# One encoder block in a new program: shared projection loop, gated branch inside attention, joined output stage, experts by token lists

**Profiler page.** The page is one execution under the profiler, slowest core; times in us unless marked ns, Lnnn a source line. Parts: engine busy times, 40 slices in busy tenths (PEclk is TensorE's granted clock), DMA queues, the critical chain, the costliest instruction groups (busy, mean ns, idle before and its releaser), DMA issues.

```text
span 1582.6 us, 20276 instructions; the slowest of 8 cores (1537.9 to 1582.6 us)
## 1 busy us (share of the span) xinstructions
PE 905.8 (57%) x5205; PEld 445.5 (28%) x5205; DVE 621.9 (39%) x963; ACT 684.6 (43%) x1503; POOL 373.2 (24%) x459
## 2 busy tenths in 40 slices
PE   0000244554999898989952198882770877677400
PEld 0000122332222222234410024440330755465300
DVE  0300434553344444421167594321673322222254
ACT  0300546664898998942254474321331322322200
POOL 4000035555300000000099873220223000000152
PEclk9999987875999999999955555556895888989755
DMA  2399479970999999994000003028114999999598
GB/s 46 85 164 171 134 85 114 107 94 1 131 109 109 108 112 109 111 108 72 1 1 0 0 2 54 1 77 274 54 54 125 315 322 318 329 324 336 186 317 286
DMA packets 52409, 211.61 MB, mean 134 GB/s; under 512 B 11586, under 2 KB 13412, under 8 KB 46660
## 3 DMA queue, kind: packets, MB, share of 16 engines
q0 software_dynamic: 16912, 82.46, 36.7%
q1 hardware_dynamic: 35380, 127.82, 27.5%
HBM read 212.83 MB, written 105.05 MB: 201 GB/s over the span
## 4 chain that ended last, share of the span: by engine, by line
PE 34%; DMA 24%; issue 11%; POOL 10%; ACT 7%; SPq 7%; DVE 7%; DVEq 0%; ACTq 0%; POOLq 0%; another core or an unknown queue 0%
PE pb L437 32%; DMA y_rows<-yv 11%; SPq L410 7%; DMA yt<-y_rows,posY 4%; POOL pr L422 4%; DMA gcol<-q_norm_gain 2%; DMA xt<-x 2%; PE pb L441 2%; DMA gqkr<-q_norm_gain 2%; POOL rg L422 2%; POOL Sst L446 2%; ACT pbuf L414 1%; DMA rbias<-b_router_expert 1%; POOL kdT L422 1%; DVE hb L433 1%
## 5 line engine op out<-in xcount | busy, mean ns | idle before, releaser
L414 ACT ACTIVATE pbuf<-pb 128x512 bf16<-128x512 f32 x512 | 260.4, 596 | 31.5 <-PE pb L437 30.7
L437 PE MATMUL pb<-pbuf,vA 128*128 128x512 bf16 x512 | 193.4, 378 | 27.6 <-ACT pbuf L414 18.8
L437 PE MATMUL pb<-qhT,khT 96*128 96x512 bf16 x512 | 185.0, 382 | 1.5 <-ACT khT L414 1.5
L717 DVE RECIPROCAL rcb<-pb 64x512 f32<-64x512 f32 x32 | 107.4, 3355 | 164.9 <-PE pb L437 164.9
L441 PE MATMUL pb<-ident,hb 128*128 128x128 bf16 x256 | 28.1, 275 | 194.1 <-DVE hb L433 111.1
L437 PE MATMUL pb<-wsl,hid 128*96 128x512 bf16 x256 | 72.5, 406 | 67.2 <-ACT yv L414 66.0
L1018 POOL DMA_INDIRECT yt<-y_rows,posY x32 | 36.6, 1143 | 309.8 <-issue 286.3
L437 PEld LDWEIGHTS pb<-pbuf,vA 128*128 128x128 bf16 x512 | 49.0, 96 | 211.3 <-issue 211.2
L437 PE MATMUL pb<-xT,wsl 128*128 128x192 bf16 x1024 | 108.0, 273 | 0.0
L437 PEld LDWEIGHTS pb<-xT,wsl 128*128 128x128 bf16 x1024 | 102.0, 111 | 10.6 <-issue 3.9
L446 DVE COPY yv<-pb 96x512 f32<-96x512 f32 x64 | 43.9, 687 | 99.3 <-DMA y_rows<-yv 51.7
(11 more groups left out here) (173 smaller groups left out, 1745.8 us busy)
## 6 DMA issues: line engine op xcount, KB each, us to landing
w_bf<-w_exp POOLq DMA_DIRECT2D x32, 1536.0 KB, 117.4
wsl<-w_bf SPq DMA_DIRECT2D x32, 1536.0 KB, 18.0
y_rows<-yv SPq DMA_DIRECT2D x32, 768.0 KB, 13.2
h_rows<-pad SPq DMA_DIRECT2D x2, 6144.0 KB, 83.7
hs<-h_rows SPq DMA_DIRECT2D x32, 384.0 KB, 18.8
xt<-x SPq DMA_DIRECT2D x16, 512.0 KB, 4.6
X<-x SPq DMA_DIRECT2D x16, 512.0 KB, 27.0
out<-X SPq DMA_DIRECT2D x16, 512.0 KB, 9.6
```

The lines of the kernel that those rows point to most:

```text
L414: return op("act", lambda e: e.activation(out=out, in_=in_, func=func, **kw), reads=reads, writes=writes, n=fsz(out))
L437: return op("pe", lambda e: e.matmul(out, lhsT=lhsT, rhs=rhs, start=start, stop=stop), reads=reads, writes=writes, n=fsz(rhs) * (4 if rhs. ...
L717: op("dve", lambda e, vrows=vrows, srows=srows, ob=ob: e.reciprocal(out=rcb[vrows, :], in_=P[ob][srows, :]), reads=[PN[ob]], writes=["rcb" ...
```

**Timings so far.**

| what | value |
|---|---|
| time before, median of 3 runs | 1575.44 us (1575.05 to 1584.25) |
| profiled execution, span of the slowest core | 1582.6 us (other cores from 1537.9) |
| TensorE matmul busy | 905.8 us (57%) |
| ScalarE busy | 684.6 us (43%) |
| VectorE busy | 621.9 us (39%) |
| GpSimd busy | 373.2 us (24%) |
| mean granted TensorE clock of that core | 0.808 |
| HBM read / written | 212.8 MB / 105.1 MB |

**Computes.**

```python
h = rms_norm(x, norm1_gain)
g_q, g_k, g_v, g_gate, g_lr_f, g_lr_b, m_q_a, m_kv_a, m_k_rope = jnp.split(h @ w_in, split_idx, axis=-1)   # 1984 columns
# group A, GLA: S_t = diag(exp(g_t)) S_{t-1} + k_t v_t^T,  o_t = q_t S_t, in chunks of 64
o_fwd = gla_chunked(q, k, v, g_f, False)
o_bwd = flip(gla_chunked(flip(q), flip(k), flip(v), flip(g_b), True))
o_gla = rms_norm(o_fwd + o_bwd, gla_out_gain) * silu(g_gate)
# group B, MLA
mq = rms_norm(rms_norm(m_q_a, mla_q_gain) @ mla_w_qb, q_norm_gain)      # 8 heads x 96
mkv = rms_norm(m_kv_a, mla_kv_gain) @ mla_w_kvb                         # 8 heads x (64 + 64)
mk = rms_norm(concat(mk_nope, m_k_rope), k_norm_gain)                   # then rotary on 32 of 96
p = softmax(q k^T * 96 ** -0.5);  o = p v
x = x + concat(gla_out, mla_out) @ w_out
# experts
h = rms_norm(x, norm2_gain)
g_idx = argmax(h @ w_router_group + b);  top 2 of the 8 experts of that group
hid = silu(h @ w_gate[e]) * (h @ w_up[e]) * gate                        # 1024 -> 256
out = x + sum_e hid @ w_down[e]                                         # 256 -> 1024
```

**Modification.**

- Barriers are gone. Every buffer is registered with its address range, and the first use of a new one waits for the operations of those that lay there. The scheduler's model has other durations, and semaphore waits are reduced to the last producer of each engine. Weights arrive repacked by the host so that each partition's part is contiguous.
- One projection loop: per 128-token tile, norm, transposes, and all 1984 columns of the input projection, with the softmax branch's second projections. The gate's sigmoid is built from Exp and Ln; the gate goes to DRAM.
- Attention: scores of two key tiles (2 x 512 queries) share one Exp of 1024 elements. In the product with the values the probabilities are now the stationary operand (128 keys x 128 queries) and the values, with one column of ones, the moving one (65 columns). GLA's 16 decay blocks and its 31 scan steps are issued between the attention groups.
- Output stage: GLA outputs, gating, output projection, second norm, router, lists, in one loop over the tiles. Row and its gate are scattered as (token, gate) pairs of 8 bytes into per-expert lists.
- Experts: 160 places each (128 and 32, the 32s of four experts computed together). Inputs are gathered from the normed rows by the list, results are scaled by the gate and added into `out` in DRAM by indirect DMAs with `compute_op=ALU.add`; those of the same place among four ("lane") wait for each other. 21 experts' weights are staged through DRAM in quarters during projections and attention, 11 are cast straight into SBUF (3 during attention, 8 in the output stage).

```diff
+        for o in self.ranged:
+            if o.lo < t.hi and t.lo < o.hi and (t.grp is None or t.grp != o.grp):
+                o.dead = True
+                if o.w is not None:
+                    t.r.append(o.w)
+                t.r.extend(o.r)
...
+        NDIR = 11
+        pieces = [(i, q) for i in range(NDIR, NE) for q in range(4)]
+        piece_i = [0]
+        def stage(n, after):
+            for _ in range(n):
+                if piece_i[0] >= len(pieces):
+                    return
+                i, q = pieces[piece_i[0]]
+                piece_i[0] += 1
+                e_ = ORDER[i]
+                r0 = e_ * 128 + q * 32
+                dma("pool", wbf[r0:r0 + 32, :], bass.AP(wexp_d, r0 * 6144, [[6144, 32], [1, 6144]]),
+                    writes=["wbf%d_%d" % (e_, q)], nbytes=32 * 6144 * 6, after=after)
...
+        def st_S3(t):
...
+            cp("act", TMf[:, t, 512:1024], P[2], ["P2"], ["qk%d" % t])
+            for kc in range(8):
+                mm(P[3], hT[i][:, kc, :], wv_v[:, kc // 2, kc % 2, :], kc == 0, kc == 7, ["hT" + sI, "wv%d" % (kc // 2)], ["P3"])
+            cp("dve", TMb[:, t, 2048:2560], P[3], ["P3"], ["vt%d" % t])
+            for kc in range(8):
+                mm(P[2], hT[i][:, kc, :], wg_v[:, kc // 2, kc % 2, :], kc == 0, kc == 7, ["hT" + sI, "wg%d" % (kc // 2)], ["P2"])
+            act(ge[:, :], P[2], AF.Exp, ["P2"], ["ge"], scale=-1.0)
+            act(ge[:, :], ge[:, :], AF.Ln, ["ge"], ["ge"], bias=1.0)
+            act(ge[:, :], ge[:, :], AF.Exp, ["ge"], ["ge"], scale=-1.0)
+            sgb = mxs(15, 512)
+            tt("dve", sgb, P[2], ge[:, :], ALU.mult, ["P2", "ge"], ["sg0"])
+            dma("sp", sgd[t * 128:(t + 1) * 128, :], sgb, reads=["sg0"], writes=["sgd%d" % t], nbytes=128 * 1024)
...
+            def s1():
+                mm(P[bk], waug[rows, dh * 128:(dh + 1) * 128], lrT[rows, hs], True, True, ["waug", "lrT"], [PN[bk]])
+                act(G[:, :], P[bk], AF.Exp, [PN[bk]], ["dG" + sI], scale=-1.0)
+                act(G[:, :], G[:, :], AF.Ln, ["dG" + sI], ["dG" + sI], bias=1.0)
+                op("dve", lambda e: e.tensor_tensor_scan(out=F[:, :], data0=smask[:, :], data1=G[:, :], initial=0.0,
+                                                         op0=ALU.mult, op1=ALU.add),
+                   reads=["smask", "dG" + sI], writes=["dF" + sI], n=1430)
...
+                sg_ = -1.0 / 16 if d_ == 0 else 1.0 / 16
+                act(E[:, :], Dt[:, :], AF.Exp, ["dD" + sI], ["dE" + sI], scale=sg_)
+                act(Dt[:, :], Dt[:, :], AF.Exp, ["dD" + sI], ["dD" + sI], scale=-sg_)
+            def s3():
+                t0 = blk * 4
+                for k_, src, sn in ((0, E, "dE" + sI), (1, Dt, "dD" + sI)):
+                    ix = dh * 2 + k_
+                    base = TMf[:, t0:t0 + 4, 512 + (k_ * 2 + hp) * 128:512 + (k_ * 2 + hp + 1) * 128]
+                    tt("pool", TMb[:, t0:t0 + 4, ix * 128:(ix + 1) * 128], base, src[:, :].rearrange("p (t n) -> p t n", t=4),
+                       ALU.mult, ["qk%d" % (t0 + j) for j in range(4)] + [sn], ["pr%d_%d" % (t0 + j, ix) for j in range(4)])
...
+        for k in range(16):
+            d_, r_ = divmod(k, 8)
+            hp, blk = divmod(r_, 4)
+            s1, s2, s3 = decay(d_, hp, blk)
+            g0 = 8 + k * 8
+            bgs.setdefault(g0, []).append(s1)
+            bgs.setdefault(g0 + 4, []).append(s2)
+            bgs.setdefault(g0 + 6, []).append(s3)
+        bgs.setdefault(8 * 17, []).append(scan_g)
+        for s in range(31):
+            g0 = 8 * 17 + 2 + int(s * 3.4)
+            if s % 2 == 0:
+                bgs.setdefault(g0, []).append(lambda s=s: scan_tr(s))
+            bgs.setdefault(g0 + 1, []).append(lambda s=s: scan_step(s))
...
+        def att_S(g):
+            u, j = divmod(g, 8)
+            h, qg = divmod(u, 4)
+            b = g % 2
+            for a in range(2):
+                kt = 2 * j + a
+                Sops[h].append(mm(P[2 * b + a], QKb[0:96, h, 1, kt * 128:(kt + 1) * 128], QKb[0:96, h, 0, qg * 512:(qg + 1) * 512],
+                                  True, True, ["kT%d" % kt] + ["qT%d" % (qg * 4 + s) for s in range(4)], [PN[2 * b + a]]))
+            exps[g] = act(pbuf[g % 3][:, :, :, :].rearrange("p a s n -> p (a s n)"), PP[b][:, :], AF.Exp,
+                          [PN[2 * b], PN[2 * b + 1]], ["pbuf%d" % (g % 3)], scale=scl_att)
+        def att_PV(g):
+            u, j = divmod(g, 8)
+            h, qg = divmod(u, 4)
+            ob = 4 + u % 2
+            O = P[ob][:, 0:264].rearrange("p (s d) -> p s d", s=4)
+            for a in range(2):
+                kt = 2 * j + a
+                for s in range(4):
+                    mm(O[:, s, 0:65], pbuf[g % 3][:, a, s, :], vA[:, kt, h, 0:65], kt == 0 and s == 0, kt == 15 and s == 3,
+                       ["pbuf%d" % (g % 3), "vA%d" % kt], [PN[ob]], skip=True)
+            if j == 7:
+                rn = "rcp%d" % (u % 2)
+                recip(rcp[u % 2][:, :], O[:, :, 64], [PN[ob]], [rn])
...
+        def edirect(u):
+            for s, hd in ((0, 1), (1, 2), (2, 4)):
+                for j in range(3):
+                    if u == 4 * (hd + 1) + j:
+                        load_direct(s, j, Sops[hd] + Sops[hd - 1] + [exps[8 * u]])
+            if u == 29:
+                dma("pool", wo[:, :, :], wout_d.ap().rearrange("p (c n) -> p c n", c=8), writes=["wo"], nbytes=128 * 8192 * 4,
+                    after=Sops[4] + Sops[5] + Sops[6])
+        for g in range(NG + 2):
+            if g < NG:
+                att_S(g)
+            for f in bgs.get(g, []):
+                f()
+            if g >= 2:
+                att_PV(g - 2)
+            if g < NG and g % 4 == 1 and g < 8 * 28:
+                stage(1, [exps[g]])
+            if g < NG and g % 8 == 2:
+                edirect(g // 8)
+        while piece_i[0] < len(pieces):
+            stage(1, [exps[NG - 1]])
...
+            X = xr[t % 3]
+            tt("dve", X[:, :], X[:, :], PP[2][:, :], ALU.add, [xn, "P4", "P5"], [xn])
+            final_ops.append(dma("sp", out_d[t * 128:(t + 1) * 128, :], X[:, :], reads=[xn], writes=["x1d%d" % t], nbytes=524288))
+            sq_, rs_ = "stx0_%d" % i, "stx1_%d" % i
+            act(sqj[:, :], X[:, :], AF.Square, [xn], ["sqj", sq_], accum_out=stx[0][i][:, :])
+            rsqrt_act(stx[1][i][:, :], stx[0][i][:, :], D, [sq_], [rs_])
+            stt(hb2[i][:, :], X[:, :], stx[1][i][:, :], g2[:, :], ALU.mult, ALU.mult, [xn, rs_, "g2"], ["hz%d" % i])
+            dma("sp", h2d[t * 128:(t + 1) * 128, :], hb2[i][:, :], reads=["hz%d" % i], writes=["h2d%d" % t], nbytes=262144)
...
+                t = 4 * q + j
                 for k in range(2):
+                    idma(ltd[:, :], posA[:, q, k, j:j + 1], lid[:, t, k, :], None, ["posI%d" % q, "lid%d" % q, "lpre0", "lpre1"],
+                         ["ls_%d_%d" % (t, k)], 4096)
...
+        for t in range(3):
+            o_load(t)
+        for step in range(NT + 3):
+            if step < NT:
+                O1(step)
+            if 0 <= step - 1 < NT:
+                O3(step - 1)
+            if 0 <= step - 2 < NT:
+                O4(step - 2)
+                if step + 1 < NT:
+                    o_load(step + 1)
+                if step % 2 == 1:
+                    for j in range(3):
+                        load_direct(3 + (step - 2) // 2, j)
+            if step < NT:
+                O2(step)
+            t = step - 3
+            if 0 <= t < NT:
+                O5(t)
+                if t % 4 == 3:
+                    route(t // 4)
...
+        def gath(i):
             e_ = ORDER[i]
+            idma(gx[i % NGX][:, :], None, h2d[:, :], lt[:, e_, 0:1], ["lt"] + h2n, ["gx%d" % (i % NGX)], 262144,
+                 bounds_check=S_LEN - 1, oob_is_err=False)
+        def gathx(qd):
+            idma(gxx[qd % 2][:, :], None, h2d[:, :], ltx[:, qd, 0:1], ["ltx"] + h2n, ["gxx%d" % (qd % 2)], 65536,
+                 bounds_check=S_LEN - 1, oob_is_err=False)
...
+        def scat(dst_idx, src, names, wnames):
+            o = idma(out_d[:, :], dst_idx, src, None, names, wnames, 1048576, compute_op=ALU.add)
+            final_ops.append(o)
+            return o
+        y_ops = []
 
         def m_D(i):
             e_ = ORDER[i]
+            qd, l_ = divmod(i, 4)
+            s_ = i % NDIR
             wv = wsl[s_][:, 4096:6144].rearrange("p (c n) -> p c n", c=2)
+            for ch in range(2):
+                for fh in range(2):
+                    mm(P[6 + ch], hid[qd % 2][:, l_, fh, 0:CM], wv[:, fh, ch * 512:(ch + 1) * 512], fh == 0, fh == 1,
+                       ["hd%d_%d" % (qd % 2, l_), "ws%d_2" % s_], [PN[6 + ch]])
+            y_, yn = yv[i % 3], "yv%d" % (i % 3)
+            if i % 2:
+                act(y_[:, :], PP[3][:, :], AF.Copy, ["P6", "P7", "lt"], [yn], scale=ltF[:, e_, 1:2])
+            else:
+                ts("dve", y_[:, :], PP[3][:, :], ltF[:, e_, 1:2], None, ALU.mult, None, ["P6", "P7", "lt"], [yn])
```

(87 more changed lines are left out.)

1671 lines of the change are left out of this document (791 added, 880 removed).

**Outcome.** The kernel now needs 30.3% less time.

The new kernel takes 1102.92 us, median of 4 runs (1093.45 to 1110.96), against 1576.08 us before (1575.05 to 1584.25): ratio 0.697, 95% interval 0.692 to 0.702. The profiled execution spans 1096.2 us on core 2; the other seven cores end between 1046 and 1063 us.

A forecast was written before the change was run, and what follows sets the result against it. It saw five successive stretches, each with its own limit: latency, ScalarE, GLA standing alone, output projection and routing, then DMA in the experts. 1582.6 - 115 + 30 - 341 - 96 gave 1060 us; predicted 1070, range 970 to 1210.

The forecast's parts named there:

- a way to 1650 us: Strongest opposite case: chained scatter-adds, spilling casts and half-clock attention products make the four stages 400, 500, 300 and 450 us.
- 25 us of loading: Start of the single projection loop: loading before its steps takes about 25 us, within 280 us for the block.
- 18 steps of 14 us: Projection loop: ScalarE and VectorE near 10 us of work each per step; with loading 280 us, minus 115.
- paired Exps for 270 us: Attention: 256 Exps of 1024 elements, at 1053 ns each, take 270 us instead of about 300.
- decays for 38: Attention: the decay's 64 activations of 512 elements add 38 us, within 325 us for the block, plus 30.
- waits of 17: Attention: waits add some 17 us to the Exps and decays, within 325 us for the block.
- about 300: Attention before the change: time in us taken for its Exps of 512 elements, at 596 ns each.
- four short products for one: Attention: PE does four short products in place of one; no time of its own given, block 325 us.
- 19 steps of 10 us: Joined output loop: 190 us with eight experts' casts beside it, while GLA's 417 us and 114 us go; minus 341.
- 265 us, minus 96: Experts: no buffered rows or final gather, but waiting scatter-adds with 20 MB of read-modify-write; 265 us, list loading inside.

**Why the prediction was right, and where its terms were not.**

The forecast was 1070 us (970 to 1210) and clearly faster; measured were 1102.92 us, 0.697 of before. Its sum gave 1060 for four blocks; by the windows of the profiled run:

| block | forecast | measured | off |
|---|---|---|---|
| start and projections | 280 us | 222 | -58 |
| attention with GLA's decays and scan | 325 | 301 | -24 |
| output stage | 190 | 204 | +14 |
| experts with lists and tail | 265 | 369 | +104 |
| sum | 1060 | 1096 | +36 |

The direction was right, and so was the mechanism ahead of the experts: stages that left every engine idle for a large part were joined and overlapped. The closeness of the total is in good part luck: blocks that came out 82 us shorter stand against blocks that came out 118 us longer. The forecast had also a way to 1650 us: scatter-adds that chain at 50 us and more per four experts, weight casts that spill over, and short products in attention at half the clock. Only the first came part of the way, with 291 / 8 = 36 us per four experts beside 265 / 8 = 33 in the sum; the output stage with its casts took 204 us, and the clock in attention was 0.96.

**The main cause of the outcome.** The kernel before ran five stretches one after the other, and in four of them no engine was busy for even 0.67 of the time; the new one overlaps them. 271 of the 486 us between the profiled runs come from the start and the projections (493 to 222 us, with TensorE busy for 202 us before and 171 now, so that mostly waiting went), 229 from GLA's remainder with the output projection and routing (433 to 204 us), while attention stayed at 301 against 295 us. The part that a run isolates is GLA under attention: with its decays and scan held back until attention had ended, and nothing else changed, attention took 273 us and GLA then stood alone for 160 us at a clock of 0.52, and the kernel took 1240.4 us, 0.782 of before instead of 0.697. The overlap is worth about 135 us by these ratios, which go by the slowest core; the other cores ended 92 to 125 us later in that run, its only one. Even without the overlap the three stages took 638 us for 728 before; these 90 us belong to the cheaper formulation and the joined stages, and no run parts them. The 271 us are read from the traces; their parts weren't separated. One thing in it was tried alone: moving 12 MB of zero rows behind the loads of `x` in the kernel before brought the first Exp from 395 to 296 us, but the kernel then took 1.018 of its time (1.006 to 1.029): DMA stayed over 0.9 busy from 300 to 795 us, and GLA's projections stood for 93 us for a bias of 0.2 KB that landed 151.5 us after its issue (25.9 before). In the new kernel these rows don't exist and eleven of the 32 experts' weights are no longer converted in DRAM (eight of them come in the output stage), and DMA has room (0.60 and 0.68 busy in projections and attention). That both were needed together is argued from these rows, not shown by a run.

**Start and projections: 25 us of loading and "18 steps of 14 us".** The loading was priced too low (41 us) and the step too high: 181 us for 18 steps are 10.1 us each. The forecast added waits to 10 us of work on ScalarE and VectorE; in the trace ScalarE has 7.5 us of work a step, VectorE 6.7 and TensorE, which the forecast didn't name, 9.1. With TensorE busy for 163.6 of 181 us at a clock of 0.98, the shares point to it, and not to those two, as what sets the step; no run tried it.

**Attention: paired Exps for 270 us, decays for 38, waits of 17.** Right in kind: ScalarE is busy for 279 of 301 us. Its work was priced too high, at 308 us, and the waits too low: 301 - 279 = 22 us. The error lies in the Exps. The forecast multiplied the mean duration by the number, 1053 ns by 256, but the records overlap: the Exps keep ScalarE busy for 249.8 us. For the same reason the 512 Exps of before were not "about 300" us but 260.4, and pairing is worth less: with two Exps of 512 elements again, the last one started 14 us later. The forecast also named ScalarE alone as the limit before, where TensorE was as busy (264 us beside 260), and took the turned product with the values as a burden, four short products for one. In the trace that product keeps TensorE busy for 108.0 us instead of 193.4, and attention alone, with GLA held back, has TensorE busy for 222 us. The room for GLA on TensorE is thus there; how much of it the turned product gave was not tried by itself.

**Output stage: 19 steps of 10 us.** 204 us measured, 10.7 a step; the term held. DMA is busy for 0.77 of it and TensorE, the busiest engine, for 124 us; what bounds the stage isn't shown.

**Experts: "265 us, minus 96".** This is the step that failed: nothing was gained here (369 us against 361), though the stage moved 60 MB from 751 to 1042 us where it had moved 109 MB in 361. The forecast named the adding and the waits but gave neither a price of its own, and it left the branch out. First, adding during the transfer makes it dear: the software queue cost 5.4 us of the 16 engines per MB against 3.3 on the other queue, and 2.9 when the same rows were written instead of added, each four experts having rows of their own. That took the median of the cores without the branch from 1024 to 976 us, 48 us (one run). Second, the waits of one scatter-add for another: with rows of their own, still added, that median went from 1049 to 1024 us, so 25 us, after which DMA was 0.98 busy. Taking only one of three waits in a row away, by a fourth output buffer, made no difference that the runs resolve (ratio 0.700 against 0.697). Third, the branch for an expert with over 160 tokens: one core in eight takes it, for 54 us behind all other work, and without it the kernel took 0.675 of before, so it costs about 34 us. The three add up to 107 us, beside the 104 that the block was off. Which branches the data takes has to be counted in, as the slowest core is the metric.

**What to carry to other kernels.**

Look for stretches in which no engine is busy for two thirds of the time and the TensorE clock is low, and issue them beneath a stage whose busiest engines leave room: here 160 us of GLA cost attention 28. Price a group of instructions by its busy time, not by mean duration times number, since records overlap: 512 Exps with a mean of 596 ns were busy for 260 us, not 305. Before moving transfers to start earlier, look whether the DMA queues are full until well after that point; if they are, an earlier start of one stage comes back as a later wait. A scatter that adds saves a buffer and a final gather, but price it by the queue's time per MB and not by its bytes: here 60 MB took nearly as long as 109 MB had. And give rare branches a place in the sum, since one core that takes them sets the time.

**What the runs showed of the hardware.**

- An indirect DMA that adds f32 rows of 4 KB into DRAM cost 5.3 to 5.4 us of all 16 engines' time per MB (gathers on the same queue included), the same rows written 2.9, beside 3.2 to 3.3 for plain transfers in the same stage and 3.4 for the indirect gathers of 4 KB rows at the end of the kernel before. Its issue on GpSimd took 1557 ns, that of a gather 1007 (medians).
- 2048 products with 65 moving columns, each with its own weight load, were busy for 108.0 us in attention against 193.4 for 512 products of 512 columns before, for the same values. The weight loads, which run beside the products, took 95.8 us against 49.0.
- With the writes of 12 MB of zero rows issued beside the weight conversions, SyncE's queue was held for 404.5 us by two of its instructions, and a load of 0.2 KB issued 120 us after that landed 151.5 us later; with the zero rows ahead of the conversions, as before, these writes held the queue for 68.1 us and that load landed after 25.9.
